# Turning the first three key heads ahead of the decay gates

**Trace summary.** The page is one execution under the profiler, slowest core; times in us unless marked ns, Lnnn a source line. Parts: engine busy times, 40 slices in busy tenths (PEclk is TensorE's granted clock), DMA queues, the critical chain, the costliest instruction groups (busy, mean ns, idle before and its releaser), DMA issues.

```text
span 968.2 us, 10749 instructions; the slowest of 8 cores (961.6 to 968.2 us)
## 1 busy us (share of the span) xinstructions
PE 878.8 (91%) x3834; PEld 585.8 (60%) x3834; DVE 851.5 (88%) x1086; ACT 585.1 (60%) x828; POOL 11.4 (1%) x7
## 2 busy tenths in 40 slices
PE   2768879998898889979999799999999999999997
PEld 1546657786466467968875456556555555666664
DVE  7887888789989989988889899888989978889897
ACT  1311212544554554647677598887876877978783
POOL 0000000000000000000000000000004000000000
PEclk9987778789899999999999888888889988888889
DMA  9999999999999999999999999999999999999991
GB/s 279 334 335 331 341 339 339 344 341 332 309 335 319 304 337 329 332 343 343 334 338 344 343 333 343 345 339 336 338 349 337 339 336 346 350 331 343 345 334 60
DMA packets 46777, 317.88 MB, mean 328 GB/s; under 512 B 5283, under 2 KB 5605, under 8 KB 9856
## 3 DMA queue, kind: packets, MB, share of 16 engines
q1 hardware_dynamic: 45074, 311.32, 94.5%
q10 hardware_dynamic: 1651, 5.89, 2.0%
HBM read 316.40 MB, written 0.52 MB: 327 GB/s over the span
## 4 chain that ended last, share of the span: by engine, by line
PE 61%; DVE 17%; DMA 14%; ACT 3%; issue 3%; SPq 0%; DVEq 0%; ACTq 0%
PE ps L1156 61%; DMA ring<-w_ada_t 11%; DVE ring L859 6%; DVE wL L851 5%; DMA ring<-w_stream 3%; ACT wH L594 2%; PE ps L1445 1%; DVE zL L1035 1%; DVE wLmore L851 1%; ACT u2f L796 1%; DVE kA L954 0%; DVE wsum L1001 0%; DVE tmp L950 0%; DVE tmp L952 0%; DVE res L1063 0%
## 5 line engine op out<-in xcount | busy, mean ns | idle before, releaser
L851 DVE TENSOR_TENSOR wL<-ring,wH 128x1024 fp32r<-128x1024 f32 (+1 forms) x230 | 270.1, 1212 | 58.0 <-ACT wH L594 57.5
L594 ACT ACTIVATE wH<-ring 128x1024 fp32r<-128x1024 f32 (+1 forms) x230 | 234.7, 1047 | 100.2 <-DMA ring<-w_stream 52.1
L859 DVE CUSTOM_DVE_ANT_0 ring<-ring,csil 128x2048 f32<-128x2048 f32 x96 | 218.2, 2286 | 12.4 <-DMA ring<-w_ada_t 12.2
L1156 PE MATMUL ps<-uH,wH 128*128 128x512 f32 x208 | 94.5, 454 | 42.5 <-DVE uL L906 22.7
L851 DVE TENSOR_TENSOR wLmore<-ring,wHmore 128x1024 fp32r<-128x1024 f32 x68 | 86.4, 1305 | 9.2 <-ACT wHmore L594 9.1
L1156 PE MATMUL ps<-uH,wL 128*128 128x512 f32 x208 | 92.8, 446 | 0.0
L1156 PE MATMUL ps<-uL,wH 128*128 128x512 f32 x208 | 92.4, 444 | 0.0
L1156 PEld LDWEIGHTS ps<-uH,wH 128*128 128x128 f32 x208 | 44.9, 216 | 62.0 <-issue 30.6
L851 DVE TENSOR_TENSOR wLmore<-more,wHmore 128x1024 fp32r<-128x1024 f32 x64 | 75.9, 1219 | 7.2 <-ACT wHmore L594 7.1
L597 ACT ACTIVATE uH<-tmp,mod 128x512 fp32r<-128x512 f32 x16 | 11.6, 723 | 112.9 <-DVE tmp L901 112.9
L594 ACT ACTIVATE wHmore<-ring 128x1024 fp32r<-128x1024 f32 x68 | 70.5, 1060 | 15.2 <-PE ps L1156 15.2
(11 more groups left out here) (218 smaller groups left out, 1523.0 us busy)
## 6 DMA issues: line engine op xcount, KB each, us to landing
ring<-w_stream SPq DMA_DIRECT2D x140, 1024.0 KB, 12.9
ring<-w_ada_t SPq DMA_DIRECT2D x96, 1024.0 KB, 12.0
more<-w_stream SPq DMA_DIRECT2D x48, 1024.0 KB, 15.7
ring<-w_first SPq DMA_DIRECT2D x8, 912.0 KB, 13.9
xk<-x_t SPq DMA_DIRECT2D x16, 256.0 KB, 13.7
xn<-x_nat ACTq DMA_DIRECT2D x4, 1024.0 KB, 9.7
ring<-w_stream SPq DMA_DIRECT2D x2, 512.0 KB, 12.7
out<-outf SPq DMA_DIRECT2D x2, 256.0 KB, 2.1
```

The lines of the kernel that those rows point to most:

```text
L594: A_(split_half(i)[0][:, 0:size], raw, ACT.Copy).then_inc(S["w_hi"], 1)
L851: V.tensor_tensor(lo[:, 0:size], raw, hi[:, 0:size].bitcast(F32), ALU.subtract)\
L859: V.tensor_tensor_reduce(out=slot[:], in0=slot[:], in1=csil[:], scale=1.0, scalar=0.0, op0=ALU.mult, op1=ALU.add, accum_out=mod[:, i:i + 1])\
L1156: return nc.tensor.matmul(out_, lhsT, rhs, start=first, stop=last, skip_group_check=True)
```

**Starting point.**

- time, median of 3 runs: 973.73 us (971.76 to 976.0)
- span of the profiled execution, slowest core: 968.2 us
- spans of the other cores: 961.6 to 966.5 us
- granted TensorE clock, median of die 0 and die 1: 0.888 and 0.926
- TensorE busy: 878.8 us (91%)
- VectorE busy: 851.5 us (88%)
- ScalarE busy: 585.1 us (60%)
- DMA: moved, mean rate: 317.88 MB, 328 GB/s
- copies `swap`, 16, mean of one: 630 ns
- products and sum of `rot`, 24, mean of one: 685 to 692 ns

**Task.**

```python
D_MODEL, SEQ, ATT_HEADS, ATT_HD, D_FF = 2048, 512, 8, 128, 5632

def rotary(t, positions):
    half = t.shape[-1] // 2
    inv_freq = ROPE_THETA ** (-jnp.arange(half, dtype=jnp.float32) / half)
    ang = positions.astype(jnp.float32)[..., None] * inv_freq
    cos, sin = jnp.cos(ang)[:, :, None, :], jnp.sin(ang)[:, :, None, :]
    t1, t2 = t[..., :half], t[..., half:]
    return jnp.concatenate([t1 * cos - t2 * sin, t2 * cos + t1 * sin], axis=-1)

def token_mixer(u, positions, w_in, w_gla_gate, b_gla_gate, gla_norm_g, w_out):
    gq, gk, gv, gr, glr, aq, ak, av = split_sizes(u @ w_in, IN_SIZES)
    gate_logits = glr @ w_gla_gate + b_gla_gate
    log_a = jax.nn.log_sigmoid(gate_logits) / GLA_TAU      # the decay gates
    o_g = gla_chunked(q_g, k_g, v_g, log_a)                # then norm and gate
    q_a = rotary(aq.reshape(B, S, ATT_HEADS, ATT_HD), positions)
    k_a = rotary(ak.reshape(B, S, ATT_HEADS, ATT_HD), positions)
    o_a = dilated_attention(q_a, k_a, v_a)
    return jnp.concatenate([o_g, o_a], axis=-1) @ w_out

# one layer
mod = silu(c) @ w_ada + b_ada                  # sh1, sc1, g1, sh2, sc2, g2
x = layer_norm(ALPHA * x + (1 + g1) * token_mixer(x * (1 + sc1) + sh1, ...))
x = layer_norm(ALPHA * x + (1 + g2) * conv_ffn(x * (1 + sc2) + sh2, ...))
```

**Modification.** Heads 0 to 2 are copied into the second and third `xk` slot in place of `tmp4`, and their products go to the first. Their `swap` waits for the last read of x (`uf_ready`) in place of the decay gates (`la_ready`), and their steps stand between the matmuls of key heads 3 and 4. The steps of heads 3 to 7 move up by two to three places. `window` waits for the turns of the first three heads as well. `FILL`, which spreads the w_ada blocks over the list, is as it was.

```diff
     between = {
-        (0, 0): [("logits", 0)], (0, 1): [("l_abs", 0)], (1, 0): [("l_exp", 0), ("kevac", FIRST_HEADS)],
-        (1, 1): [("l_log", 0)], (2, 0): [("la", 0), ("kevac", FIRST_HEADS + 1)], (2, 1): [("swap", 0)],
-        (3, 0): [("kevac", FIRST_HEADS + 2), ("rot", 0), ("swap", 1)], (3, 1): [("rot", 1), ("swap", 2), ("window", 0)],
-        (4, 0): [("kevac", FIRST_HEADS + 3), ("rot", 2), ("swap", 3)], (4, 1): [("rot", 3), ("swap", 4)]}
+        (0, 0): [("logits", 0), ("swap", 0)], (0, 1): [("l_abs", 0), ("rot", 0), ("swap", 1)],
+        (1, 0): [("l_exp", 0), ("kevac", FIRST_HEADS), ("rot", 1), ("swap", 2)], (1, 1): [("l_log", 0), ("rot", 2)],
+        (2, 0): [("la", 0), ("kevac", FIRST_HEADS + 1)], (2, 1): [("swap", 3)],
+        (3, 0): [("kevac", FIRST_HEADS + 2), ("rot", 3), ("swap", 4)], (3, 1): [("rot", 4), ("swap", 5), ("window", 0)],
+        (4, 0): [("kevac", FIRST_HEADS + 3), ("rot", 5)], (4, 1): [("swap", 6)]}
...
         if part == 1:
             base.append(("kevac", AH - 1))
-        if part < 4:
-            base.append(("rot", 4 + part))
-        if part < 3:
-            base.append(("swap", 5 + part))
+        if part < 2:
+            base.append(("rot", 6 + part))
+        if part == 1:
+            base.insert(len(base) - 1, ("swap", 7))
...
                 elif step == "window":
                     act.wait_ge(S["ul_ready"], KT)
+                    act.wait_ge(S["rot_step"], 3 * FIRST_HEADS)
...
                 elif step == "swap":
-                    act.wait_ge(S["la_ready"], 1)
+                    act.wait_ge(*((S["uf_ready"], KT) if i < FIRST_HEADS else (S["la_ready"], 1)))
                     act.wait_ge(S["ka_ready"], i + 1)
                     if i >= 2:
                         act.wait_ge(S["rot_step"], 3 * (i - 1))
                     for lo, hi in ((0, 64), (64, 0)):
-                        A_(tmp4[lo:lo + 64, 1 + i % 2 * 2, :], kA[hi:hi + 64, i, :], ACT.Copy)\
+                        to = xk[lo:lo + 64, 1 + i % 2, :] if i < FIRST_HEADS else tmp4[lo:lo + 64, 1 + i % 2 * 2, :]
+                        A_(to, kA[hi:hi + 64, i, :], ACT.Copy)\
                             .then_inc(S["swap_ready"], 1)
...
                 elif step == "rot":
-                    t1, t2 = tmp4[:, 2, :], tmp4[:, 1 + i % 2 * 2, :]
+                    if i < FIRST_HEADS:
+                        t1, t2 = xk[:, 0, :], xk[:, 1 + i % 2, :]
+                    else:
+                        t1, t2 = tmp4[:, 2, :], tmp4[:, 1 + i % 2 * 2, :]
```

**After the run.** The kernel needs nearly the same time, 0.33% less.

| | before | after |
|---|---|---|
| median | 973.99 us (971.11 to 993.64, 19 runs) | 970.9 us (966.24 to 983.58, 19 runs) |
| ratio, 95% interval | | 0.9967 (0.9951 to 0.9982) |
| span of the profiled execution, slowest core | 968.2 us | 964.7 us |
| spans of all cores | 961.6 to 968.2 us | 961.0 to 964.7 us |
| VectorE busy | 851.5 us (88%) | 847.6 us (88%) |

The ratio stands for 3.2 us (1.8 to 4.8). Disturbed executions are left out of every ratio, but not out of the ranges of the medians.

A forecast was written before the change was run, and what follows sets the result against it. The memory stream binds, and for a short while VectorE. Of 3.0 us missed from 222 to 270 us, 2.2 us count after the new delay: 973.7 - 2.2 = 971.5 us, range 968.5 to 975.5.

The forecast's parts named there:

- The bound: Whole stretch to 270 us: the memory stream binds, falling behind only from 222 to 270 us, where VectorE is nearly full.
- Three turns in VectorE's waits: From 166 to 198 us: 9.1 us of VectorE idle time takes 6.2 us of turns, delaying what follows at most about 1 us.
- Three places freed from 227 us on: Turns at 227, 238 and 240 us go, so VectorE reaches 249 us up to 5 us sooner.
- The lead is capped by what the stream had missed: From 222 to 270 us the stream missed 3.0 us against 341 GB/s; about that much lead survives and no more.
- The term that missed: New delay before 202 us takes back part of the 3.0 us, leaving 2.2 us of gain.
- The way to a slower end: From 166 to 198 us, ScalarE copies and turns ahead of splits delay slot returns: 2 us lost, 976 us; slower by over 0.5%: 0.07.
- Another rival, ScalarE: ScalarE's wait ahead of splits is the cost: without it ratio 0.997 to 0.998, first queries 3 us or more earlier; no chance given.

The follow-up runs named there:

- the first pair: The kernel before and the full change as first measured and profiled: 973.99 us against 970.9 us, ratio 0.9967.
- a kernel with VectorE's work and order of before: Kernel before with three scratch slots for swapped heads in place of two: 980.66 us against 981.4, ratio 1.0004.
- the three kernels with the long stage: Change with heads 3 to 7 put back (0.9989), change with idle turns in freed places (0.9989), kernel before with a third scratch slot (1.0004).

**Why the prediction was right.**

The main cause: the stream from HBM is full in the 40 us before (DMA share 1.00, 341 GB/s), but from 222 to 270 us the share fell to 0.94 and the rate to 319.5 GB/s (medians of eight cores), because VectorE, which hands slots back, was full of turns: eight of 2.05 us each, the rotations of the key heads, between its reads of slots. The change takes three turns, 6.2 us, out of VectorE's way there and does them where VectorE waited for data. The rate rose to 337.5 GB/s, the first query group came 4.9 us sooner, and the kernel took 970.9 us against 973.99, ratio 0.9967 (0.9951 to 0.9982); measured again, 0.9970 (0.9955 to 0.9984).

- **The bound.** It was said that the stream binds and falls behind only from 222 to 270 us, while VectorE holds slots. Right for that stage. The Trainium skill, page "DMA: Bandwidth & Descriptors", section Specifications, puts what HBM gives one core at about 358 GB/s. This trace agrees: from 182 to 222 us, with a DMA share of 1.00, the eight cores of the kernel before moved 340 to 343 GB/s each.
- **Three turns in VectorE's waits.** It was said that 9.1 us of idle time from 166 to 198 us hold the 6.2 us. Right: with those three turns cut to one of 512 columns (4.9 us less on VectorE) the kernel took 967.24 us, in full 967.58 us. The page "Perfetto Trace Analysis" of the Trainium skill, section Optimization Strategy, says that where the most-contended engine changes over time, interleaving the regimes may help; the trace agrees, for work went from a stretch where VectorE binds into one where the stream does.
- **Three places freed from 227 us on.** It was said that the turns at 227, 238 and 240 us go and that VectorE gets up to 5 us ahead. The number of turns is right, two of the places are not: those at 227, 245 and 247 us went, and those at 238 and 240 us stayed. The lead is that of three turns either way. Of VectorE's splits of weight blocks, the sixth after the pair at 235 us ends at 249.5 us and ended at 253.5 us, 4.0 us sooner, and the queries come 4.9 us sooner. That the place counts and not the sum of the work was shown twice, in the stage from the first copy of attention keys to that of the first query group (92.4 us before, 87.2 us with the change). With the first three turns early, but the others where they were, it took 92.1 us, and the time was 0.9989 of before. With idle turns of the same size put back into the freed places it took 93.8 us and again 0.9989. The two times have intervals that reach to 0.9967 and 0.9969, so it is the stage, apart on every core, that decides; for the time itself it is argued. Both were measured apart from the first pair, on a chip where a kernel with VectorE's work and order of before took 92.5 us.
- **The lead is capped by what the stream had missed.** It was said that the stream missed 3.0 us and that no more than about that survives. The 4.9 us at the queries are 2.9 us at the first attention exponential. 2.5 us were regained from 222 to 270 us, and the chain left its wait for the weight stream, at 337 us, 3.0 us sooner. The agreement to a few tenths is in part luck, for the gain is only known as 1.8 to 4.8 us, and the 3.0 us were counted on one core: the two cores of the same execution with a granted clock of 1.0 moved 330 and 329 GB/s, which by the same count is 1.5 and 1.7 us, and their stage was as long (90.7 and 92.3 us). For the whole kernel the cap is not shown: with all eight turns cut to a column the ratio was 0.9940 (0.9923 to 0.9957), about 6 us. In the same stage that kernel is no faster than the change (87.7 us), so what it gains beyond comes from elsewhere; where is open.
- **The term that missed.** From the 3.0 us the forecast took 0.8 us off, for a delay of at most 1 us of what follows the early turns, and came to 2.2 us. No such cost was seen: the decay gates came 0.8 us later after the keys in one profile and 0.1 us sooner in the other, and cutting the early turns changed the time by 0.3 us. The measured gain is 3.2 us (1.8 to 4.8) and 2.9 us (1.6 to 4.4), so the 3.0 us without the deduction would have been the nearer number, though 2.2 us lies inside both intervals.
- **The way to a slower end.** Extra copies on ScalarE and turns ahead of the splits were feared to delay slots where the stream has no slack, with 976 us. The change adds no copy, it only moves those of three heads, and the rates from 166 to 198 us are 337 to 349 GB/s, as before (337 to 352). A VectorE that waits for data has no ready slot to hold back.
- **Another rival, ScalarE.** In the kernel before ScalarE stood 4.4 us ahead of a copy, with splits behind it. With a third scratch slot that wait is gone, and the time is the same, 1.0004 (0.9976 to 1.0032), as is the stage, 92.5 us: the splits then wait for w_stream.

**What to carry to other kernels.**

In a kernel fed by one ring the engine that hands slots back matters in two ways: where it waits for data, more work on it is free until the waits are used up, and where it is full, work taken off it feeds the stream. So look for the stretches in which the DMA rate falls below its usual value, count the missing bytes as time (here 3.0 us), and take that as a first guess at the worth of work moved out of there. It is one case that bears this out (3.2 and 2.9 us), the count depends on the core (1.5 to 4.1 us in one execution, from 330 to 312 GB/s), and cutting all turns brought about 6 us. Work moved out of a stretch in which the stream is full brought no gain clear of noise (0.9989, 0.9967 to 1.0011) and no shorter stage.

**What had not been expected of the hardware.**

TensorE's mean granted clock from 182 to 222 us was 0.81 of 2.4 GHz in the profiles of the kernel before and of the change (medians of the cores), and 1.0, the upper level, in four profiles taken together on one chip, though TensorE had the same matmuls to do. The first two profiles have two cores each at 1.0 as well. The stage did not care: keys to queries took 90.7 and 92.3 us on those two cores of the kernel before, and 92.1 to 93.7 us on the six at 0.81. At the higher clock TensorE only ran out of weights sooner. In one execution of the change, from 230 to 238 us, core 0, at 1.0 until 222 us, was busy 1.83 of the 8 us, and core 3, at 0.81, all of them; from 226 to 246 us core 0 waited 9.8 us for split weights and core 3 2.9 us.

```profile
230.00:238.00 8.00, 1.83 (x5) 1.05 (x6) 7.84 (x10) 4.07 (x6) 0.00 (x0) 0.65 1.01 341
230.00:238.00 8.00, 8.00 (x32) 5.29 (x31) 7.59 (x10) 4.01 (x6) 0.00 (x0) 0.81 0.99 338
```

The dip of the stream that the forecast counted goes with this clock. From 222 to 270 us the kernel before moved 330 and 329 GB/s on the cores at 1.0 and 312 to 320 on those at 0.81, and on the chip where all cores had 1.0 the three kernels with the long stage moved 329.5 to 332.5 (medians). Why the dip is shallower with a stage as long is open.
